# The last 2 MB of expert weights split by columns instead of rows, in a dilated-attention, S5 and mixture-of-experts block

### What does this kernel compute?

```python
def _moe(h, w_router, b_router, w_gate_up, b_gate_up, w_down, b_down):
    ...
    def expert_block(args):
        xb, e = args
        gu = xb @ w_gate_up[e] + b_gate_up[e]
        gate, up = gu[:, :D_EXPERT], gu[:, D_EXPERT:]
        gate = jnp.minimum(gate, SWIGLU_LIMIT)
        up = jnp.clip(up, -SWIGLU_LIMIT, SWIGLU_LIMIT)
        act = gate * jax.nn.sigmoid(SWIGLU_ALPHA * gate) * (up + 1.0)
        return act @ w_down[e] + b_down[e]

    ys = lax.map(expert_block, (xs, block_exp)).reshape(n_rows, d)
    out = jnp.zeros((t + 1, d), h.dtype).at[row_tok].add(ys * row_w[:, None])[:t]
    return out.reshape(bsz, seq, d)
...
        x = x + _moe(_rmsnorm(x, norm2[l]), w_router[l], b_router[l], w_gate_up[l], b_gate_up[l], w_down[l], b_down[l])
```

### What was edited?

The last transfer is cut by columns. Its first part (1 MB) brings columns 0 to 511 of the four row blocks, its second and third (512 KB each) columns 512 to 1023 of blocks 4 and 5, and of 6 and 7. TensorE multiplies the four blocks for the left columns, then waits for the copy and scatters two banks, and then does the same for the right columns. The sums and stores follow in the order of the scatter: left columns of both token halves first.

```diff
@@ SyncE, the last transfer
-                    sp.dma_start(place[:, 0:SLOT], src[:, 0:SLOT]).then_inc(landed(PEN_Q, i), 16)
-                    sp.dma_start(place[:, SLOT:2 * SLOT], src[:, SLOT:2 * SLOT]).then_inc(M["last_unit"], 16)
+                    to, of = (r.rearrange("p (k n) -> p k n", k=4) for r in (place, src))
+                    sp.dma_start(to[:, :, 0:512], of[:, :, 0:512]).then_inc(landed(PEN_Q, i), 16)
+                    sp.dma_start(to[:, 0:2, 512:1024], of[:, 0:2, 512:1024]).then_inc(M["last_high"], 16)
+                    sp.dma_start(to[:, 2:4, 512:1024], of[:, 2:4, 512:1024]).then_inc(M["last_rows"], 16)
@@ SyncE, the stores
             for n in range(4):
-                t, ch = n // 2, slice(512 * (n % 2), 512 * (n % 2) + 512)
+                t, ch = n % 2, slice(512 * (n // 2), 512 * (n // 2) + 512)
                 sp.wait_ge(S["summed"], n + 1)
@@ VectorE, the sums
                 for n in range(4):
-                    t, ch = n // 2, n % 2
+                    t, ch = n % 2, n // 2
                     dve.wait_ge(S["acc_done"], p * 4 + n + 1)
                     o = x1[:, t, 512 * ch:512 * ch + 512]
-                    V.tensor_tensor(o, o, banks[n][:, :], ALU.add).then_inc(S["summed"], 1)
+                    V.tensor_tensor(o, o, banks[2 * t + ch][:, :], ALU.add).then_inc(S["summed"], 1)
@@ VectorE, the copy of the last expert's left half
-                dve.wait_ge(M["unit_used"], EXPERTS * UNITS)
+                dve.wait_ge(M["unit_used"], EXPERTS * UNITS - 1)
                 V.tensor_copy(ysb[CAP:2 * CAP, 0:512], banks[6][0:CAP, :]).then_inc(M["y_low"], 1)
@@ TensorE, the scatter
-            def last_scatter(p):
-
-                pe.wait_ge(M["y_low"], p * 33 + 33)
-                pe.wait_ge(M["y_high"], p * 33 + 33)
-                for n in range(4):
-                    scatter_bank(n).then_inc(S["acc_done"], 1)
+            def last_scatter(p, half):
+
+                pe.wait_ge(M["y_high" if half else "y_low"], p * 33 + 33)
+                for t in range(TT):
+                    scatter_bank(2 * t + half).then_inc(S["acc_done"], 1)
@@ TensorE, the last down product
-                down(PEN + 1, range(4, KT), acT_last, banks[6])
+                for half, landed_by in enumerate(((full(PEN_Q, 2 * UNITS - 2, PEN_G), None),
+                                                    ((M["last_high"], 16), (M["last_rows"], 16)))):
+                    for kt in range(4, KT):
+                        if kt % 2 == 0 and landed_by[kt // 2 - 2]:
+                            pe.wait_ge(*landed_by[kt // 2 - 2])
+                        w = place(PLACE[PEN + 1, KT + kt // 2])[:, D * (kt % 2):D * (kt % 2) + D]
+                        ins = mm(banks[6][CAP * half:CAP * half + CAP, :], acT_last[:, kt, :], w[:, 512 * half:512 * half + 512],
+                                 start=False, stop=kt == KT - 1)
+                    ins.then_inc(M["unit_used"], 1)
+                    last_scatter(0, half)
```

### What did one profiled run look like?

How to read it: one execution, slowest core, us unless ns; L and a number is a source line. 1 busy time by engine, 2 the same in 40 slices (tenths; PEclk the granted TensorE clock), 3 DMA queues, 4 the chain that set the end, 5 groups by cost and what they waited for, 6 DMA issues and landing times.

```text
span 1208.2 us, 14522 instructions
## 1 busy us (share of the span) xinstructions
PE 1139.6 (94%) x5772; PEld 532.7 (44%) x5772; DVE 418.3 (35%) x816; ACT 202.8 (17%) x382; POOL 54.7 (5%) x70
## 2 busy tenths in 40 slices
PE   5799999999999999998989999999898999999996
PEld 4356888744443434343433333434343333333332
DVE  7869865363222222322222222222222222222222
ACT  4312453121111111111111111101110111011100
POOL 3830000020000000000000000000000000000000
PEclk9999999998999999999999999999999999999999
DMA  9925134678999999999999999999999999999995
GB/s 329 281 71 175 70 140 192 216 302 333 411 429 427 429 426 428 429 428 429 429 429 429 428 429 428 429 429 429 429 428 429 429 428 429 429 429 427 426 430 198
DMA packets 48728, 444.29 MB, mean 368 GB/s; under 512 B 7984, under 2 KB 10160, under 8 KB 23632
## 3 DMA queue, kind: packets, MB, share of 16 engines
q1 hardware_dynamic: 47968, 441.39, 88.4%
q10 hardware_dynamic: 720, 2.36, 0.8%
HBM read 442.42 MB, written 1.31 MB: 367 GB/s over the span
## 4 chain that ended last, share of the span: by engine, by line
PE 56%; DMA 39%; DVE 2%; ACT 2%; issue 0%; SPq 0%; ACTq 0%; DVEq 0%
DMA ring<-w_gate_up 23%; PE bank L1508 21%; DMA rest<-w_gate_up 10%; PE bank L1524 8%; PE bank L1355 4%; PE bank L1478 4%; PE bank L1322 4%; PE bank L1471 3%; DMA rest<-w_down 3%; PE bank L1404 2%; DMA ring<-coef_rows 1%; PE bank L1515 1%; PE bank L1398 1%; PE bank L1278 1%; PE bank L1611 1%; PE bank L1309 1%
## 5 line engine op out<-in xcount | busy, mean ns | idle before, releaser
L1508 PE MATMUL bank<-ring,rest 128*64 128x512 f32 x1440 | 335.5, 605 | 16.6 <-DMA ring<-w_gate_up 16.4
L1508 PEld LDWEIGHTS bank<-ring,rest 128*64 128x64 f32 x1440 | 102.7, 139 | 225.9 <-issue 183.5
L540 ACT ACTIVATE rest<-bank 128x256 f32<-128x256 f32 (+3 forms) x188 | 90.3, 496 | 532.0 <-PE bank L1515 306.0
L1524 PE MATMUL bank<-ring,rest 128*64 128x512 f32 x736 | 168.1, 598 | 0.0
L1508 PE MATMUL bank<-rest 128*64 128x512 f32 x480 | 118.7, 605 | 14.6 <-DMA rest<-w_gate_up 14.6
L1114 DVE COPY rest<-bank 64x512 f32<-64x512 f32 x30 | 20.5, 683 | 295.4 <-PE bank L1524 295.4
L1106 DVE CAST rest<-rest 96x64 bf16 (+1 forms) x30 | 5.7, 191 | 292.2 <-PE bank L1508 292.2
L698 ACT ACTIVATE rest<-rest 64x512 f32<-64x512 f32 x60 | 37.5, 624 | 339.5 <-DVE rest L1089 339.5
L1471 PE MATMUL bank<-rest 128*128 128x128 f32 x516 | 91.2, 307 | 1.0 <-DVE rest L1079 1.0
L1471 PEld LDWEIGHTS bank<-rest 128*128 128x128 f32 x516 | 70.5, 200 | 43.7 <-issue 39.6
L1524 PEld LDWEIGHTS bank<-ring,rest 128*64 128x64 f32 x736 | 48.7, 136 | 85.1 <-issue 81.4
(11 more groups left out here) (276 smaller groups left out, 828.8 us busy)
## 6 DMA issues: line engine op xcount, KB each, us to landing
ring<-w_gate_up SPq DMA_DIRECT2D x96, 2048.0 KB, 25.5
ring<-w_down SPq DMA_DIRECT2D x48, 2048.0 KB, 28.7
rest<-w_gate_up SPq DMA_DIRECT2D x32, 2048.0 KB, 25.5
rest<-w_down SPq DMA_DIRECT2D x15, 2048.0 KB, 28.7
ring<-w_in SPq DMA_DIRECT2D x19, 1024.0 KB, 7.3
ring<-w_out SPq DMA_DIRECT2D x4, 1024.0 KB, 6.9
rest<-b_tr SPq DMA_DIRECT2D x1, 2048.0 KB, 17.7
ring<-coef_rows ACTq DMA_DIRECT2D x1, 2048.0 KB, 18.0
```

The source lines that it names most:

```text
L540: copy = lambda o, i, **k: nc.scalar.activation(o, i, ACT.Copy, **k)
L1508: ins = mm(banks[4 + ch][CAP * half:CAP * half + CAP, :], here[:, kt, CAP * b:CAP * b + CAP], slot(q, kt)[:, D * half + 512 * ch:D * half ...
L1524: ins = mm(banks[7][CAP * half:CAP * half + CAP, :], acT[:, kt, :], w[:, 512 * half:512 * half + 512], start=kt == 0, stop=kt == KT - 1)
```

### How long did it take before?

| What | us |
|---|---|
| median of 3 runs (lowest, highest) | 1206.12 (1205.77, 1207.43) |
| the profiled execution's own time | 1209.98 |
| its span | 1208.2 |
| PE (TensorE matmul) busy in the span | 1139.6 |
| DMA in the chain that ended last | 39% of the span |
| PE in the chain that ended last | 56% of the span |

### What was expected?

TensorE, then the stores, were taken to bound the kernel. The last sum 4.2 us later, less what early stores give back, made 1.3 more, or 2.4 with a long issue; 1.8 was taken: 1207.9 us, range 1206.2 to 1210.4.

### What happened to the run time?

Change in run time: +0.31%.

The changed kernel took 1210.08 us (median of 8 runs, 1207.77 to 1211.31), the kernel before 1206.41 us (8 runs, 1204.76 to 1207.43) beside it: a ratio of 1.0031, 95% interval 1.0022 to 1.004. The change makes the kernel slower by 0.3%, 3.7 us.

The account below looks back on a forecast made before the run.

Parts of the forecast that it names:

- That transfers do not bound the end: Last expert's down product: it ran 7.10 us without a stop, so the last 2 MB is in place when wanted.
- The strongest way to slower: Left half in 2 KB pieces lands after 1192.3, TensorE stalls some 1 us, the 1.618 us store issue returns: 1209.6 us.
- That a lone half costs as much as the pair: Last product, blocks 4 to 7: eight records of each column half cost 3.5 us, twice in a row; overlap lost.
- The shift of the last sum: End of the last expert's sums: last sum ends at about 1205.3, 4.2 us later than before.
- What the stores give back: Behind the sums: four stores already out, so only 1.2 to 2.5 of 6.5 us from first to last issue remain.
- a long issue: SyncE's stores: one store behind the sums again takes 1.618 us to issue, making the span 2.4 us more, not 1.3.
- the old 3.2 us: Kernel's end: from the last store's issue at about 1206.3 to the end of the span, 3.2 us as before.
- The side of the line: Whole kernel against the 0.2% line: faster 0.04, within 0.2% 0.54, slower 0.42.

### Why was the prediction right in the mechanism and short in the size?

The main cause of the 3.7 us is that the last product no longer uses both 64-column parts of TensorE's array at once. It took 7.10 us before the change and takes 10.65 us after it. With each half's row blocks spread over both parts (two of them into a bank that is never added, so a part of the result was left out), and all else of the change kept, the kernel took 1206.04 us against 1206.97 for the kernel before (ratio 0.9997, 0.9987 to 1.0007): 3.38 us of product time, and with it the whole loss, were gone.

- **That transfers do not bound the end: right.** The prediction read from the old product, which ran 7.1 us without a stop, that the last 2 MB is in place when TensorE wants it. In the changed kernel neither half was waited for, and with only the transfer cut by columns the kernel took 1206.53 us against 1206.97 (ratio 1.0001, 0.999 to 1.0012). The margins were small: the left piece landed 1.0 us before its product began, and with the cut transfer and the old alternating product, which needs a right piece at that point too, TensorE stopped for 0.44 us. The strongest way to slower was a left half that lands late and stalls TensorE some 1 us; it did not happen. There was no idle time of TensorE for the change to fill: it hides work behind a transfer that has landed.
- **That a lone half costs as much as the pair: right.** It was read from the full-width scatter, whose records step by 0.46 us as the pairs of half-width ones do. The eight records of the left half start 0.43 us apart and take 3.41 us in the chain, the right ones 3.59; 3.5 each was forecast. The Trainium skill says in "TensorEngine Tiling (Array Packing)", section "Key Properties", that different tiles of the array can run matmuls in parallel; by that rule two halves cost the time of one, and the trace agrees: two records per 0.43 us step when alternating, one when separated.
- **The shift of the last sum: near.** 4.2 us later was forecast; the distance from the start of the product to the end of the last sum grew from 12.29 to 16.79 us, 4.5. Of it 3.55 is product (10.65 less 7.10), 0.6 the second copy on the path (0.60 us), and 0.3 the scatter in two pieces (1.98 + 2.00 for 3.71).
- **What the stores give back: the step that failed.** Forecast was that behind the later last sum only 4.2 us would remain, 5.3 with a long issue, where 7.1 stood before, so 1.8 to 2.9 us given back and 1.8 us net. Measured is 6.04 us for 7.12: 1.08 given back and 3.42 net. The issues went as forecast: the long one did come (1.12 us), and the last store was issued 1.5 us behind the last sum, between the 1.0 and 2.1 of the forecast. The wrong term is what follows: from the last issue to the end of the span the prediction took the old 3.2 us, and it was 4.5, 1.3 us more; with the 0.3 us of the later last sum that is the 1.6 us between 1.8 and 3.42. The old figure was one reading of a term that varies: in four variants without a pause between the stores it was 2.8 to 3.7 us. With all stores of the changed kernel held until the last sum, the stretch behind that sum was 7.95 us for 6.04, 1.9 more, but the kernel took 4.3 us more than the one before (ratio 1.0041, 1.0027 to 1.0055), which does not separate it from the changed kernel's 3.7. The kernel before issued from its first sum on, so with 7.12 us it had 0.8 of these 1.9 us already.
- **The side of the line: missed.** The likeliest case was put within 0.2% (0.54), slower at 0.42; the measured ratio is 1.0031, with its whole interval above 1.002. The time, 1210.08 us, lies within the range of 1206.2 to 1210.4, near its upper end, while the 1.8 us forecast is half of the 3.7 measured: that it fell inside is owed to the range's width. The way named for such a result (1209.6 us) was a left half that lands late together with a long issue. Only a long issue came, and the forecast had allowed for it; what went beyond was the last store's landing and 0.3 us of the later last sum.

What stays open is why the last store ended 4.5 us after its issue began, 4.1 of it to its landing. Both profiles with four stores out early and a pause before the other four show the 4.1 us on the last store and 4.5 from its issue to the end; with no pause the longest landing was 3.0 to 3.7. A slow landing is not new: in the kernel before, the fifth store took 3.7 us and the last one 2.8. In the changed kernel nearly all of the last store had been moved long before it landed at 1207.6: from 1205.5 to 1207.3 the stores' queue moved 6 packets, where one store has 80, and beside them one packet of 16 KB and one of 8 KB from the instruction queues. Whether those held the last ones up was not tried. A contention with the left half's stores was not tried; the changed kernel's DMA engines had finished the left half's stores by 1198.8 us, 2.3 us ahead of the first late one.

### What carries over to other kernels?

Before splitting a product in time so that its first half can go ahead, see in the trace whether its halves run side by side now: x16 of 64-column records in the time of eight full-width ones means that a lone half costs the whole. If a half must go ahead, split it so that it still fills both parts of the array, here by row blocks, whose two sums then have to be added; the run that did this left the addition out, so its price is not known. And overlapping work with a transfer pays only where a wait for that transfer ends last; an unbroken stretch of TensorE behind the landing says that none does. A tail after the last issue is better taken from several profiles than from one: here it ran from 2.8 to 4.5 us.

### What did the runs show of the hardware?

- Records for different 64-column parts can run side by side even when they are not neighbours in the program. With all eight left ones ahead of all eight right ones and nothing between, the steps held 1, 1, 1, 1, 2, 2, 2, 2, 1, 1, 1, 1 records, 5.18 us in the chain instead of some 6.9, and the kernel lost 1.7 us instead of 3.7. The record that ends the left half lies in the eighth step and the one that ends the right half in the twelfth; two records of one part never shared a step in the changed kernel. The Trainium skill, in "TensorE: Matmul & The Clock Gate", section "The mechanism", has matmuls start and end strictly in program order; this run's steps do not fit that, and the measurement decides.
- Issues of 128 KB stores are uneven: most occupy SyncE's queue for about 0.6 us, but before the change two among the eight took 1.24 and 1.62 us, and after it one took 1.12.
- With the end of the weight stream cut into 2 KB pieces, its issues took longer: the left piece of 1 MB occupied SyncE's queue for 0.62 us and the two right ones of 512 KB for 4.13 and 8.52, where the two 1 MB parts took 0.33 and 0.43 before. Why the later ones take so much longer is not shown. The queue's next issue came only at 1194.88, and the right pieces landed at 1189.0 and 1190.3, ahead of their product at 1194.98.
- Two executions of kernels alike up to the second-last transfer issued it 3.2 us apart (1157.40 and 1154.19) and landed it 3.6 apart (1188.65 and 1185.04), as much as the change costs. Spans of single profiles cannot judge such a change; distances from a common event can.
